# The order of requests, stores and weight splits in the second layer's input projection

## The diff under test

On SyncE a turn `i` requests weights `2i`, then stores pair `i - 2`, then requests weights `2i + 1` and the modulation pieces of pair `i - 1`; before, it requested both weights, the pieces of pair `i`, and stored pair `i - 1`. After the turns come the weights of `glr` (pack 24), the last pieces, the store of pair 10, the first late unit's weights (pack 24 again), and the store of pair 11. That late unit's load is taken out of `gated`. On ScalarE the high part of unit `2i + 2` is made ahead of the eviction of pair `i`, and that of unit `2i + 3` behind it.

```diff
-                def body(i):
-                    for s in range(2):
-                        unit(PACK_IN[1] + 2 * i + s, use + 2 * i + s, (use + s) % 2)
-                    ada_pair(ada0 + i)
+                def body(i, stored=None):
+                    unit(PACK_IN[1] + 2 * i, use + 2 * i, use % 2)
+                    if stored is not None:
+                        store(stored)
+                    unit(PACK_IN[1] + 2 * i + 1, use + 2 * i + 1, (use + 1) % 2)
+                    if not isinstance(i, int) or i:
+                        ada_pair(ada0 + i - 1)
 
                 body(0)
-                with sp.Fori(1, 5) as i:
-                    body(i)
-                    store(i - 1)
+                body(1)
+                with sp.Fori(2, 5) as i:
+                    body(i, i - 2)
                 for i in range(5, 9):
-                    body(i)
-                    store(i - 1)
+                    body(i, i - 2)
                     save(1, 2 * i - 10)
                 with sp.Fori(9, PAIRS_IN) as i:
-                    body(i)
-                    store(i - 1)
+                    body(i, i - 2)
                 unit(PACK_IN[1] + 24, use + 24, (use + 24) % 2)
+                ada_pair(ada0 + PAIRS_IN - 1)
+                store(PAIRS_IN - 2)
+                unit(PACK_IN[1] + 24, LATE, LATE % 2)
                 store(PAIRS_IN - 1)
...
             def gated():
-                for i, pack in enumerate((24, 0, 4)):
+                for i, pack in ((1, 0), (2, 4)):
                     unit(PACK_IN[1] + pack, LATE + i, (LATE + i) % 2)
...
                 for i in range(PAIRS_IN):
-                    for s in range(2):
-                        if i:
-                            hi_at(base, i, s)
                     run(at, i)
+                    hi_at(base + 2 * i + 2, 0, 0)
                     a.wait_ge(unit_used, base + 2 * i + 3)
                     a.wait_ge(st_done, 16 * i + 16)
                     a.activation(stage[:, 0, :], bank(2 * (i % 2)), ACT.Copy).then_inc(free0, 1)
-                hi_at(base + 24, 0, 0)
+                    if i < PAIRS_IN - 1:
+                        hi_at(base + 2 * i + 3, 0, 0)
                 hi_at(base + 25, 0, 0)
```

## What the kernel has to compute

```python
for l in range(DEPTH):
    mod = (jax.nn.silu(c) @ ada_w[l] + ada_b[l])[:, None, :]
    sh1, sc1, g1, sh2, sc2, g2 = jnp.split(mod, 6, axis=-1)
    h = rmsnorm(x, norm_g[l, 0]) * (1 + sc1) + sh1
    ...
def odd_mixer(h, w_in, w_g2, b_g2, head_g, w_out):
    proj = (h @ w_in).astype(f32)
    q, k, v, r, glr = ...        # columns of proj
    log_a = jax.nn.log_sigmoid(glr @ w_g2 + b_g2) / C_TAU
    o = gla(q, k, v, log_a)
    ...
```

## The kernel as it stood

| | |
|---|---|
| time, median of 3 runs | 2658.5 us (2657.66 to 2662.53) |
| profiled execution | 2661.66 us, span 2659.7 us |
| TensorE busy, whole span | 2523.3 us (95%) |
| first projection matmul (L826) | starts at 1416.83 us |
| first matmul of a late unit (L1057) | starts at 1563.79 us |
| stretch 1408 to 1580 us | PE busy 164.19, DVE 98.59, ACT 56.81, POOL 74.52 of 172 us |
| granted TensorE clock in that stretch | 0.99 |
| DMA in that stretch | 205 GB/s |

### One profiled run, no edit

How to read it: one execution, slowest core, us unless ns; L and a number is a source line. 1 busy time by engine, 2 the same in 40 slices (tenths; PEclk the granted TensorE clock), 3 DMA queues, 4 the chain that set the end, 5 groups by cost and what they waited for, 6 DMA issues and landing times.

```text
span 2659.7 us, 33905 instructions
## 1 busy us (share of the span) xinstructions
PE 2523.3 (95%) x12152; PEld 2063.6 (78%) x12152; DVE 1360.0 (51%) x1877; ACT 1078.4 (41%) x1837; POOL 1150.2 (43%) x648
## 2 busy tenths in 40 slices
PE   5999999998999999999999999998999999999996
PEld 3777777777778888888887778887878888888885
DVE  6576665542465333555356536668466332355145
ACT  3354544343454332335233326656554333334222
POOL 0111111011656777444444434444656777544443
PEclk8999999999999999999999999999999999999998
DMA  6233332324333122443434741223233222343343
GB/s 265 65 110 103 112 102 84 98 92 174 95 108 107 66 94 79 135 143 95 160 125 163 274 141 64 71 71 127 88 99 115 80 87 72 117 144 111 111 135 110
DMA packets 106886, 305.14 MB, mean 115 GB/s; under 512 B 11456, under 2 KB 11776, under 8 KB 106752
## 3 DMA queue, kind: packets, MB, share of 16 engines
q1 hardware_dynamic: 106752, 303.40, 33.9%
HBM read 262.46 MB, written 40.89 MB: 114 GB/s over the span
## 4 chain that ended last, share of the span: by engine, by line
PE 61%; issue 17%; POOL 7%; DVE 6%; ACT 3%; DVEq 2%; DMA 2%; POOLq 2%; SPq 1%; ACTq 0%
PE ps L826 8%; PE ps L830 8%; PE ps L827 8%; PE ps L1225 5%; PE ps L1226 5%; POOL w_lo L700 5%; PE ps L1229 5%; PE ps L988 3%; PE ps L1256 3%; PE ps L1259 3%; PE ps L1253 3%; PE ps L1057 2%; PE ps L954 2%; PE ps L975 2%; DVEq L2262 1%
## 5 line engine op out<-in xcount | busy, mean ns | idle before, releaser
L700 POOL TENSOR_TENSOR w_lo<-w_raw,w_hi 128x1024 fp32r<-128x1024 f32 x258 | 634.5, 2462 | 1316.6 <-ACT w_hi L1324 571.0
L826 PE MATMUL ps<-h_hi,w_hi 128*128 128x512 f32 x1272 | 510.2, 401 | 17.6 <-DVE h_lo L1866 7.3
L827 PE MATMUL ps<-h_lo,w_hi 128*128 128x512 f32 x1272 | 499.2, 392 | 0.0
L1324 ACT ACTIVATE w_hi<-w_raw 128x1024 fp32r<-128x1024 f32 x178 | 188.3, 1059 | 437.5 <-PE ps L1259 288.7
L830 PE MATMUL ps<-h_hi,w_lo 128*128 128x512 f32 x1272 | 315.5, 390 | 0.0
L1934 DVE TENSOR_TENSOR a_lo<-arena,a_hi 128x512 fp32r<-128x512 f32 x88 | 205.5, 2336 | 208.2 <-ACT a_hi L1791 208.2
L826 PEld LDWEIGHTS ps<-h_hi,w_hi 128*128 128x128 f32 x1272 | 240.7, 189 | 83.6 <-DVE h_lo L1866 14.4
L827 PEld LDWEIGHTS ps<-h_lo,w_hi 128*128 128x128 f32 x1272 | 241.1, 190 | 50.3 <-issue 2.4
L830 PEld LDWEIGHTS ps<-h_hi,w_lo 128*128 128x128 f32 x1272 | 239.8, 189 | 50.1
L1225 PE MATMUL ps<-comb,w_hi 128*128 128x512 f32 x560 | 217.8, 389 | 0.0
L1226 PE MATMUL ps<-comb,w_hi 128*128 128x512 f32 x560 | 217.8, 389 | 0.0
(11 more groups left out here) (269 smaller groups left out, 4255.7 us busy)
## 6 DMA issues: line engine op xcount, KB each, us to landing
w_raw<-weights SPq DMA_DIRECT2D x286, 512.0 KB, 3.6
arena<-ada_w SPq DMA_DIRECT2D x80, 512.0 KB, 3.6
arena<-act_d SPq DMA_DIRECT2D x72, 256.0 KB, 3.7
act_d<-ybuf SPq DMA_DIRECT2D x56, 256.0 KB, 2.2
arena<-ada_w SPq DMA_DIRECT2D x8, 1024.0 KB, 14.9
x<-xT SPq DMA_DIRECT2D x4, 2048.0 KB, 13.3
glr<-weights SPq DMA_DIRECT2D x14, 512.0 KB, 3.6
rinv<-weights SPq DMA_DIRECT2D x28, 256.0 KB, 4.1
```

The lines of the kernel that those rows point to most:

```text
L700: pool.tensor_tensor(w_lo[:, s, :], w_raw[:, s, :], w_hi[:, s, :].bitcast(f32), ALU.subtract).then_inc(lo_done, 1)
L826: pe.matmul(bank(b), w, high[:, k, :], start=k == 0, stop=False)
L827: pe.matmul(bank(b), w, low[:, k, :], start=False, stop=False)
L1324: a.activation(w_hi[:, slot, :], w_raw[:, slot, :], ACT.Copy).then_inc(hi_done, 1)
```

## A guess before measuring

TensorE was taken to bound the projection at 10.88 us a pair, plus waits of 5.8 and 2.0 us, 7.8 in all; nearly all regained gave 2651 us, 7.5 us less, range 2647 to 2658 us.

## Measured

New time over old: 1.0032, so close to no change.

The changed kernel takes 2667.57 us (median of 6, 2663.0 to 2673.55), the kernel before 2660.06 us beside it (median of 6): ratio 1.0032, 95% interval 1.002 to 1.0043. It is slower by about 7.5 us.

A forecast was written before the change was run, and what follows sets the result against it.

The forecast's parts named there:

- TensorE sets the end here, and what it gains or loses reaches the end: In the projection: TensorE paces at 5.44 us a unit, 10.88 us a pair, nearly all other engine work hidden behind it.
- Weights, the high part and the last store out of each other's way give nearly all of 7.8 us back: TensorE's projection waits: 5.8 us for high parts at three units, 2.0 us at the first late unit, nearly all regained.
- VectorE's loop from request to request takes 10.5 to 11.5 us: Modulation loop: 3.6 us request to piece, up to 4.6 us summing, eviction, two or three issues, beside the pair's 10.88.
- VectorE may drift a few us, and the banks leave about a pair of room: Projection's twelve pairs: VectorE, without a piece in hand, may fall a few us behind; banks absorb about a pair.
- The way to the other side: a loop of 12.5 us, VectorE 19 us behind, some 9 us of waits for banks and for the last eviction, 2660 us: Strongest counter-case: shared DMA slows VectorE's loop, room is used up, TensorE waits before the late units; no separate chance given.
- Nothing gets longer: Whole change: nothing is added and no instruction gets longer.

## Afterwards

### Why the prediction was wrong

**Main cause.** (A unit is 128 output columns of the projection, two units make a pair, and the high part of a unit's weights is what ScalarE writes before TensorE can begin the unit.) The requests for the modulation pieces, one turn later, go out only after the store of the pair whose pieces came before, and that store waits for VectorE's eviction (its copy of a pair's second bank), which stands behind the sum of those pieces. VectorE has nothing in hand any more and turns once in some 12 us (12.10 in the turn that begins with the request at 1518.85, 12.26 in the mean of nine) where TensorE needs a pair every 10.88 us. It is 6.3 us behind at pair 0, cannot make that up, and by pair 9 it copies its bank 10.85 us after the pair's end (0.03 us in the kernel before). The norm work for the second half that follows that copy comes late with it, ScalarE writes the results ahead of the high part of unit 22 in its program, and TensorE stands still for 7.9 us and loses 10.2. With nothing but the requests put back a turn, the changed kernel took 2656.68 us beside 2661.17 for the kernel before (ratio 0.9981, 0.9971 to 0.9992) where the full change gave 1.0032 (1.002 to 1.0043). With nothing but the later requests put into the kernel before, it took 2695.3 us beside the same 2661.17.

Point by point:

- *TensorE sets the end here, and what it gains or loses reaches the end.* Right: the projection, from the first unit's low part to the first late unit's, grew by 7.8 us in the traces, and the kernel's median by 7.5.
- *Weights, the high part and the last store out of each other's way give nearly all of 7.8 us back.* Right for unit 4 (2.1 us lost before, nothing after), for unit 10 (2.5 to 0.7) and for the first late unit (2.3 to nothing), some 6 us in all. Wrong for unit 8, which lost 4.8 us instead of 2.0: its high part, too, stood behind norm work of ScalarE that waited 8.7 us for VectorE. That the high part now stands ahead of the eviction but still behind the norm work was left out of account.
- *VectorE's loop from request to request takes 10.5 to 11.5 us.* The mechanism was seen, the size was not. The term that was too small is the time from request to piece: 3.6 us, the first piece of one pair at a DMA share of 0.62 (1432 to 1436), measured 4.95 us in the turn from 1518.85 at a share of 1.02 (1518.80 to 1523.80). Pieces landed 3.4 to 6.9 us after their request in the kernel before, 5.2 in the median, and 4.7 to 6.8 us in the changed one, 5.6 in the median. The turn came to 12.1 us.
- *VectorE may drift a few us, and the banks leave about a pair of room.* This is the step that failed. The lag was 10.85 us by pair 9: VectorE began 6.3 us behind, which the prediction did not count (4.1 us of it stood in the kernel before, and the first sum took 6.80 us in place of 4.63), and its own turns made none of that up. And the banks were not the first to run out. The chain was VectorE's copy, its norm work, ScalarE's norm writes and, next in ScalarE's program, the high part that TensorE needs. With the high part moved ahead of the norm work and the requests left late, the kernel took 2659.89 us (ratio 0.9992, 0.9982 to 1.0001): VectorE still waited 35.1 us for pieces and was 11.3 us behind at pair 9, but 7.7 us of the changed kernel's time were gone.
- *The way to the other side: a loop of 12.5 us, VectorE 19 us behind, some 9 us of waits for banks and for the last eviction, 2660 us.* The loop was about right. The lag was smaller than that, its effect came in another place, and the loss was larger: 14.0 us in new or longer losses, against some 6 won.
- *Nothing gets longer.* Not quite: after two of the new waits TensorE ran at half its clock for a while, which makes 4.8 us of a wait of 2.96 and 10.2 of one of 7.9.

The Trainium skill, in "DMA: Bandwidth & Descriptors", section "Rules for kernel authors", advises to issue a transfer early, compute, and wait for it late. This case's traces agree: VectorE's waits for pieces were 5.2 us with a pair requested ahead, 39.0 without.

What the later requests were good for is seen too: put back a turn, unit 4 waits 3.12 us, because the weights stand in the queue behind the request, and with the later requests it does not wait. That is in the first turns; in the last ones, where the lag is paid, the earlier requests hold nothing up. No run moved the first turns' requests alone.

### What to carry to other kernels

Before a request is moved behind another instruction of an in-order queue, write out the loop that it closes, from the request to the next request, with the landing time of the busy stretch and not of a quiet one, and compare it with the turn of the engine that sets the pace: a loop that is a little too long keeps every lag that the stage began with and adds to it. VectorE's lag of some 11 us cost most where an in-order queue put work that waited for it ahead of work that TensorE needed, so look for such a meeting point, not only for buffers that run out. A request that stands in the way in the first turns might be moved in those turns alone; that was not tried here.

### What the runs showed of the hardware

TensorE's clock fell after some waits, and the length of the wait alone does not tell which. In the changed kernel it waited 2.96 us until 1460.56, and then ran at half (columns: stretch, its us, busy us and instructions of PE, PEld, DVE, ACT, POOL, then granted clock, DMA share, GB/s):

```profile
1461.50:1465.00 3.50, 3.50 (x10) 2.67 (x10) 3.33 (x3) 0.84 (x2) 3.50 (x2) 0.51 0.53 166
1465.00:1475.00 10.00, 9.62 (x43) 7.68 (x42) 7.20 (x8) 3.04 (x5) 1.60 (x2) 1.00 0.61 198
```

With the high part ahead of the norm work it waited 2.93 us until 1548.03, and the clock stayed at its upper level:

```profile
1548.00:1552.00 4.00, 3.97 (x18) 3.33 (x19) 3.75 (x5) 1.62 (x2) 4.00 (x2) 1.00 0.52 118
```

With the later requests alone put into the kernel before it waited 2.31 us until 1454.80, and the clock fell all the same (the stretch below holds both levels):

```profile
1454.80:1460.00 5.20, 5.20 (x16) 4.11 (x17) 3.57 (x2) 1.55 (x2) 5.20 (x2) 0.67 0.40 161
```

With ScalarE's order alone undone in the changed kernel, it fell even after a wait of 1.88 us (granted 0.67 from 1504.80 to 1510.00). A granted clock of 0.51 is the lower of the two levels, 1.2 of 2.4 GHz. The Trainium skill, in "TensorE: Matmul & The Clock Gate", section "HAM oscillation — how this bites in real kernels", tells of a kernel in which TensorE waits for data ahead of each group of matmuls, is set back to half rate by that wait and starts the next group slowly. The changed kernel's trace agrees, with 4.8 us lost to a wait of 2.96; after the wait of 2.93 us nothing of the kind is seen.

VectorE's sums and GpSimd's low parts took turns. The same pair of sums took 2.66 us where GpSimd was idle (at 1474.64 in the kernel before, at a DMA share of 1.04) and 4.63 us where low parts ran beside it (at 1451.09, DMA share 0.00). Of the 144 sums of one piece between 1405 and 1600 us in the six traces, the 64 that began while no low part ran took 1.28 to 1.29 us, and the other 80 ended 1.08 to 1.10 us after the end of the low part that was running, whether 0.2 or 2.4 us of it were left. This lengthens the loop: with 2.66 us for its two sums in place of 4.74 the turn of 12.10 us would take 10.0, an estimate from these rows and less than TensorE's 10.88. No run here was made to separate the two engines.
